# The last thirty weight granules of a decoder layer, fetched in one transfer each or in two of 64 partitions

## The chip, the cores and the metric

The kernel runs on the eight cores of one Trainium2 chip, as one program per core. Nothing passes between the cores: each computes 32 of the 256 rows of the output and reads all the weights itself. The time is that of the slowest core, in microseconds (us), as the device counts it. One die holds cores 0 to 3, the other cores 4 to 7.

## The reference, cut to what matters

The reference is one layer of a decoder on 256 tokens of width 2048, all in float32. The changed transfers bring weights of the last of its three parts, the feed-forward network:

```python
hf = rmsnorm(x, g[5])
gate, up = jnp.split(hf @ w_gate_up[l], 2, axis=-1)     # 2048 -> 2 x 5632
y = (jax.nn.silu(gate) * up) @ w_down[l]                # 5632 -> 2048
x = x + rmsnorm(y, g[6])
```

Ahead of it stand a mixing part (dilated attention on 8 heads beside a gated linear recurrence on 8 heads, one input and one output projection) and a cross-attention into 256 memory rows.

## The kernel before

Each core holds its 32 rows as small stationary operands of TensorE (32 columns wide, four of them side by side in the array) and lets the weights pass as the moving operand. So each weight is read once from the device memory by each core. The weights come as 276 **granules**, `stream` in the code, numbered g from 0 to `G_END - 1` = 275. A granule is 128 partitions by 2048 float32, 1024 KB (8 KB per partition); the 32 granules of the last third of gate and up (`w_gu_last`, g = 216 to 247) have 1536 float32 per partition, 768 KB. The order at the end is: gate and up of the last third (216 to 247), then the down projection, in 16 granules (248 to 263) and 12 granules (264 to 275).

All but three of them pass through a ring of 11 buffers in SBUF, `ring`, each with its own semaphore `granule_landed[i]`. SyncE (SP) issues the transfers one after the other in the order of the stream. Before each it waits for two things: that TensorE has used what was in the buffer (`granule_used`, 11 granules back), and, at L317, that the granule `on_the_way(g)` places earlier has landed. `on_the_way` so sets how many granules are on the way when one has just been issued: 4 as a rule, 5 for `w_gu_last`, and 3 for the last ten. The last granule is cut in two by columns (L323: three quarters of the columns, then one quarter), over all 128 partitions both times.

TensorE takes the granules in the same order: `granule(g)` waits for the landing, and `project` issues four matmuls with it (they show as eight instructions, since float32 takes two passes). In the down projection (L370) `keep_busy` adds three matmuls of 128x256 on constants (L681) behind each granule from g = 252 to 273; their result is not used. Behind the last granule (L704) come the sum of squares, the normalization and the output's two stores.

Of the kernel before, what the change touches and what calls it, by code (L numbers as in the profile page):

```python
# [25 lines left out]

CORES = 8
P = 128
D = 2048
SEQ = 256  # L30
OWN = SEQ // CORES
PAST = SEQ - OWN
TILES = P // OWN
KT = SEQ // P
DC = D // P
NB = D // TILES
BC = NB // P
OUT_HALVES = (slice(0, NB // 2), slice(NB // 2, NB))
# [3 lines left out]
HEAD_GROUPS = HEADS // TILES  # L42
CROSS_DH = D // TILES
HG_WIDTH = HEADS * DH
# [12 lines left out]
DMA = 16  # L57
RING = 11
SPARE = 3
GRANULE = D  # L60

# [15 lines left out]
G_GU = (G_CO + DC, G_CO + DC + 2 * DC, G_CO + DC + 4 * DC + TILES * 4)  # L77
G_DOWN = (G_GU[1] + 2 * DC, G_GU[2] + 2 * DC, G_GU[2] + 2 * DC + TILES * 4)
G_END = G_DOWN[2] + TILES * 3
SPARE_AT = G_AV  # L80
FILLERS = 3
FILLED = range(G_END - 24, G_END - 2)

# [22 lines left out]

def on_the_way(g):

    if G_END - g <= 10:
        return 3  # L110
    return 5 if G_GU[2] <= g < G_DOWN[1] else 4


def trunk(nc, d, beta_dram, out):
    ctx = ExitStack()
    with ctx:
        def sb(name, shape, dt=F32):
            return ctx.enter_context(nc.sbuf_tensor(name, shape, dt))

        def sem(name):  # L120
            return ctx.enter_context(nc.semaphore(name))


        ring = sb("ring", [P, RING, GRANULE])
        rows = sb("rows", [P, KT, D])
        h_t = sb("h_t", [P, DC, SEQ])
        wide = sb("wide", [P, D])
        wide_t = sb("wide_t", [P, DC, P])
# [63 lines left out]
        granule_landed = [sem(f"granule_landed{i}") for i in range(RING)]  # L192
        spare_landed = [sem(f"spare_landed{i}") for i in range(SPARE)]
        last_landed = [sem("first_part_landed"), sem("second_part_landed")]
        granule_used = sem("granule_used")
        x_landed = [sem(f"x_landed{t}") for t in range(KT)]
        mem_landed = [sem(f"mem_landed{t}") for t in range(KT)]
# [85 lines left out]
        ring_order = [g for g in range(G_END) if g not in aside]  # L283
        ring_at = {g: n for n, g in enumerate(ring_order)}

        @block.sync
        def _(sp):
            for t in range(KT):
                sp.dma_start(rows[:, t, :], d["x_rows"][t]).then_inc(x_landed[t], DMA)
            for g, source in enumerate(stream):  # L290
                if g == G_CQ:

                    sp.wait_ge(rows_summed, 4 * BC)
                    for t in range(KT):
                        sp.dma_start(rows[:, t, :], d["mem_rows"][t]).then_inc(mem_landed[t], DMA)

                    sp.wait_ge(decay_scored, HEAD_GROUPS)
                    sp.dma_start(g_row_mem, d["g_mem"]).then_inc(g_mem_landed, DMA)
                if g == SPARE_AT:

                    sp.wait_ge(decay_scored, HEAD_GROUPS)
                    for n, later in enumerate(aside):
                        sp.dma_start(spare[:, n, :], stream[later]).then_inc(spare_landed[n], DMA)
                if g == GAINS_AT:

                    sp.wait_ge(scores_done, HEAD_GROUPS)
                    sp.dma_start(gain_in, d["gain_rows"][:, 0:GAIN_HG * NB]).then_inc(gain_landed, DMA)
                if g in aside:
                    continue
                n = ring_at[g]  # L310
                if n >= RING:

                    sp.wait_ge(granule_used, ring_order[n - RING] + 1)
                if n >= RING > on_the_way(g):

                    at, turn = (n - on_the_way(g)) % RING, (n - on_the_way(g)) // RING
                    sp.wait_ge(granule_landed[at], DMA * (turn + 1))  # L317
                if g < G_END - 1:
                    sp.dma_start(ring[:, n % RING, 0:source.shape[-1]], source).then_inc(granule_landed[n % RING], DMA)  # L319
                    continue  # L320

                for part, landed in zip(LAST_PARTS, last_landed):
                    sp.dma_start(ring[:, n % RING, :].rearrange("p (j n) -> p j n", j=TILES)[:, :, part],  # L323
                                 source.rearrange("p (j n) -> p j n", j=TILES)[:, :, part]).then_inc(landed, DMA)
            sp.wait_ge(res_ready, 3)
            sp.dma_start(out[:, OUT_HALVES[0]], res[:, OUT_HALVES[0]]).then_inc(out_stored, DMA)
            sp.wait_ge(out_stored, 2 * DMA)

        @block.tensor
        def _(pe):  # L330
            def granule(g):
                if g in aside:
                    pe.wait_ge(spare_landed[g - aside[0]], DMA)
                    return spare[:, g - aside[0], :]
                n = ring_at[g]
                pe.wait_ge(granule_landed[n % RING], DMA * (n // RING + 1))
                return ring[:, n % RING, :]

            def tile(to, j, n=NB, at=0):
# [26 lines left out]
            def project(to, operand, g, first, last):  # L366

                w = granule(g)
                for j in range(TILES):
                    mm = nc.tensor.matmul(tile(to, j), operand, w[:, j * NB:(j + 1) * NB], start=first, stop=last)  # L370
                mm.then_inc(granule_used, 1)

            def project_heads(to, operand, g, first, last):

                w = granule(g)
                for j in range(TILES):
                    mm = nc.tensor.matmul(tile(to, j), operand[:, OWN * j:OWN * (j + 1)], w[:, j * NB:(j + 1) * NB],  # L377
                                          start=first, stop=last)
                mm.then_inc(granule_used, 1)
# [67 lines left out]
            def output_gate(k):  # L447

                w = granule(G_GATE[k])
                for i in range(2):  # L450
                    c = 2 * k + i
                    for j in range(TILES):
                        at = (i * TILES + j) * HEAD_GROUPS * DH
                        mm = nc.tensor.matmul(tile(big[3], j, HEAD_GROUPS * DH), h_t[:, c, PAST:SEQ],
                                              w[:, at:at + HEAD_GROUPS * DH], start=c == 0, stop=c == DC - 1)
                mm.then_inc(granule_used, 1)
# [118 lines left out]
            for k in range(DC):  # L575
# [3 lines left out]
                g = k // TILES  # L579
# [3 lines left out]
                if GAINS_DUE <= k < GAINS_DUE + GAIN_HG:  # L583
                    n = k - GAINS_DUE
# [24 lines left out]
            for c in range(DC):  # L609
                j, i = divmod(c, BC)  # L610
# [38 lines left out]
            for c in range(DC):  # L649
                j, i = divmod(c, BC)  # L650
# [27 lines left out]
            def keep_busy():  # L678

                for _ in range(FILLERS):  # L680
                    nc.tensor.matmul(big[3][:, 0:SEQ], ident, ones[:, :], start=True, stop=True)  # L681
# [652 lines left out]
```

## Time and profile before

| | us |
|---|---|
| median of 3 runs (lowest to highest) | 856.97 (856.92 to 858.15) |
| the profiled execution's own time | 858.66 |
| its span on the slowest core (core 3) | 856.9 |
| spans of the other cores | 853.9 to 856.0 |
| busy time of TensorE's matmuls in the span | 623.3 |

The span runs from the first to the last instruction of a core. The views name an engine, a line of the kernel (L319), the tile written and the tile read, the count, and microseconds. "SPq" is SyncE's queue, where transfers are issued. PEclk is the clock granted to TensorE as a part of its full speed. The DMA share is the mean busy share of the core's 16 DMA engines.

### The profile page before, as it was taken

The numbers are of one execution on the slowest core, as the hardware profiler recorded it, in microseconds if no ns is written. First come the engines' busy times: TensorE is split into PE (matmuls) and PEld (weight loads), VectorE is DVE, ScalarE is ACT, GpSimd is POOL, SyncE is SP. The second block draws the span as 40 slices with busy tenths as digits, with TensorE's granted clock in tenths as the row PEclk, the third lists the DMA queues.
The fourth block names the chain that finished last, engine by engine and source line by source line (L and its number), as shares of the span: only waits on it lengthen the run. The fifth ranks groups of instructions, "written<-read, shape, count | busy, mean of one in ns | idle before, by whom it ended". The sixth has DMA issues, their size and how long they took to land.

```text
span 856.9 us, 8514 instructions; the slowest of 8 cores (853.9 to 856.9 us)
## 1 busy us (share of the span) xinstructions
PE 623.3 (73%) x3727; PEld 232.2 (27%) x3727; DVE 74.0 (9%) x146; ACT 66.5 (8%) x129; POOL 2.8 (0%) x14
## 2 busy tenths in 40 slices
PE   4998889996778755966556556656666666667997
PEld 1565657892111211711011000100000010002443
DVE  2200264220011100100010000000000000000000
ACT  3200131210030100100010000000000000000000
POOL 1000000000000000000000000000000000000000
PEclk9999999997557678975555555555555555556887
DMA  8999999999999999999999999999999999999997
GB/s 272 341 350 337 332 343 341 344 324 341 338 347 329 344 340 344 327 341 346 346 325 344 336 348 335 346 327 350 343 337 336 346 336 337 338 327 336 343 311 242
DMA packets 42109, 286.41 MB, mean 334 GB/s; under 512 B 4746, under 2 KB 6355, under 8 KB 10452
## 3 DMA queue, kind: packets, MB, share of 16 engines
q1 hardware_dynamic: 41386, 285.41, 98.4%
q8 instruction: 29, 0.48, 0.2%
q10 hardware_dynamic: 688, 0.47, 0.2%
q14 instruction: 6, 0.05, 0.0%
HBM read 285.34 MB, written 0.26 MB: 333 GB/s over the span
## 4 chain that ended last, share of the span: by engine, by line
DMA 98%; SPq 1%; issue 0%; PE 0%; ACT 0%; DVE 0%; DVEq 0%
DMA ring<-in_w_gu 23%; DMA ring<-in_w_down 16%; DMA ring<-in_w_gu_last 10%; DMA ring<-in_w_q 8%; DMA ring<-in_w_cq 6%; DMA ring<-in_w_cv 6%; DMA ring<-in_w_ck 6%; DMA ring<-in_w_co 6%; DMA ring<-in_w_out 4%; DMA ring<-in_w_av 4%; DMA ring<-in_w_gz 3%; DMA ring<-in_w_hv 3%; DMA ring<-in_w_k 3%; SPq L319 1%; PE bank L704 0%
## 5 line engine op out<-in xcount | busy, mean ns | idle before, releaser
L674 PE MATMUL bank<-ring,early 128*32 128x512 f32 (+1 forms) x768 | 166.5, 963 | 98.7 <-DMA ring<-in_w_gu 72.7
L370 PE MATMUL bank<-ring,early 128*32 128x512 f32 x600 | 120.7, 899 | 53.1 <-DMA ring<-in_w_down 25.8
L674 PEld LDWEIGHTS bank<-ring,early 128*32 128x32 f32 x768 | 19.7, 139 | 242.3 <-DMA ring<-in_w_gu 168.1
L471 PE MATMUL bank<-h_t,ring 128*128 128x256 f32 x256 | 59.1, 390 | 6.3 <-DMA ring<-in_w_f 6.3
L471 PEld LDWEIGHTS bank<-h_t,ring 128*128 128x128 f32 x256 | 49.2, 195 | 18.2 <-DMA ring<-in_w_f 8.2
L370 PEld LDWEIGHTS bank<-ring,early 128*32 128x32 f32 x600 | 14.8, 130 | 139.8 <-DMA ring<-in_w_down 59.6
L681 PE MATMUL bank<-ones,consts 128*128 128x256 f32 x132 | 41.0, 456 | 0.0
L399 PE MATMUL bank<-att_t,rows 128*128 128x128 f32 x320 | 37.0, 276 | 1.5 <-DVE att_t L965 0.6
L399 PEld LDWEIGHTS bank<-att_t,rows 128*128 128x128 f32 x320 | 36.3, 192 | 2.3 <-DVE att_t L965 0.8
L377 PE MATMUL bank<-ring,early 128*32 128x512 f32 x128 | 21.0, 739 | 19.1 <-DMA ring<-in_w_ck 18.4
L681 PEld LDWEIGHTS bank<-ones,consts 128*128 128x128 f32 x132 | 27.1, 220 | 26.1 <-issue 22.6
L370 PE MATMUL bank<-ring,mix_t 128*32 128x512 f32 x104 | 24.1, 1019 | 10.5 <-DMA ring<-in_w_out 10.5
L377 PE MATMUL bank<-ring,wide_t 128*32 128x512 f32 x128 | 21.7, 798 | 10.2 <-DMA ring<-in_w_cv 10.2
L950 ACT ACTIVATE early<-bank 128x512 f32<-128x512 f32 (+1 forms) x3 | 1.7, 561 | 302.1 <-PE bank L674 302.1
L1207 DVE TENSOR_TENSOR early<-bank,early 128x512 f32<-128x512 f32 (+1 forms) x3 | 1.9, 647 | 256.1 <-ACT early L950 256.1
L386 PE MATMUL bank<-h_t,wide_t 128*128 128x256 f32 x96 | 23.4, 394 | 0.0
L999 DVE TENSOR_TENSOR early<-bank,gains 128x512 f32<-128x512 f32 x3 | 2.1, 691 | 216.1 <-ACT q_rows L757 216.1
L386 PEld LDWEIGHTS bank<-h_t,wide_t 128*128 128x128 f32 x96 | 18.3, 197 | 5.9 <-issue 3.6
L370 PE MATMUL bank<-ring,h_t 128*32 128x512 f32 x128 | 15.0, 597 | 0.0
L348 PE MATMUL bank<-consts,rows 128*128 128x128 f32 x64 | 11.6, 328 | 3.9 <-DVE rows L1027 3.1
L364 PE MATMUL bank<-early,ones 1*128 1x512 f32 x16 | 14.4, 1034 | 0.0
L757 ACT ACTIVATE q_rows<-bank 128x512 f32<-128x512 f32 (+1 forms) x5 | 2.3, 468 | 125.8 <-PE bank L704 70.2
(148 smaller groups left out, 290.0 us busy)
## 6 DMA issues: line engine op xcount, KB each, us to landing
ring<-in_w_gu SPq DMA_DIRECT2D x64, 1024.0 KB, 12.4
ring<-in_w_down SPq DMA_DIRECT2D x43, 1024.0 KB, 12.1
ring<-in_w_gu_last SPq DMA_DIRECT2D x32, 768.0 KB, 11.7
ring<-in_w_q SPq DMA_DIRECT2D x16, 1024.0 KB, 15.0
ring<-in_w_cq SPq DMA_DIRECT2D x16, 1024.0 KB, 12.5
ring<-in_w_ck SPq DMA_DIRECT2D x16, 1024.0 KB, 12.3
ring<-in_w_cv SPq DMA_DIRECT2D x16, 1024.0 KB, 12.3
ring<-in_w_co SPq DMA_DIRECT2D x16, 1024.0 KB, 12.2
```

What stands on the lines that cost most here:

```text
L319: sp.dma_start(ring[:, n % RING, 0:source.shape[-1]], source).then_inc(granule_landed[n % RING], DMA)
L348: mm = nc.tensor.transpose(turned[at][:, n * P:(n + 1) * P], source, ident)
L364: return nc.tensor.matmul(to, ones[0:1, 0:P], rhs, start=start, stop=stop)
L370: mm = nc.tensor.matmul(tile(to, j), operand, w[:, j * NB:(j + 1) * NB], start=first, stop=last)
L377: mm = nc.tensor.matmul(tile(to, j), operand[:, OWN * j:OWN * (j + 1)], w[:, j * NB:(j + 1) * NB], start=first, stop=last)
L386: mm = nc.tensor.matmul(to[:, 0:SEQ], wide_t[:, c, :], h_t[:, c, :], start=c == 0, stop=c == DC - 1)
L399: mm = nc.tensor.matmul(big[n][:, i * P:(i + 1) * P], rows[:, t, c * P:(c + 1) * P], att_t[:, g % 2, t * P:(t + 1) * P], start=t == 0, sto ...
L471: mm = nc.tensor.matmul(big[1 + h % 2][:, 0:SEQ], w[:, c * P:(c + 1) * P], h_t[:, c, :], start=c == 0, stop=c == DC - 1)
L674: mm = nc.tensor.matmul(tile(to[half], k, width), op_t[:, i, OWN * j:OWN * (j + 1)], w[:, k * width:(k + 1) * width], start=c == 0, stop=c ...
L681: nc.tensor.matmul(big[3][:, 0:SEQ], ident, ones[:, :], start=True, stop=True)
L757: nc.scalar.activation(scratch, source, ACT.Square, accum_out=to_col).then_inc(squared, 1)
L999: nc.vector.tensor_tensor(tmp, y, gains[:, k, :], ALU.mult).then_inc(post_scaled, 1)
```

## The change

The 29 granules g = 246 to 274 (`HALVED`) no longer come as one transfer each. Each comes as two: partitions 0 to 63, and partitions 64 to 127, with the rows of the source that belong to them. The two use different semaphores, and TensorE waits for both. The rule for what is on the way is counted in halves there: 8 halves for g = 246 to 255, 7 for 256 to 265, 6 for 266 to 275. Before, it was 5 granules for 246 and 247, 4 for 248 to 265, and 3 from 266 on. SP now has such a wait ahead of each half. The last granule is cut as before.

```diff
+HALVED = range(G_END - 30, G_END - 1)
 def on_the_way(g):
-    if G_END - g <= 10:
-        return 3
     return 5 if G_GU[2] <= g < G_DOWN[1] else 4
+def halves_on_the_way(g):
+    if G_END - g <= 10:
+        return 6
+    return 7 if G_END - g <= 20 else 8
...
+            def half_landed(m):
+                n, upper = divmod(m, 2)
+                if upper and ring_order[n] in HALVED:
+                    sp.wait_ge(upper_landed[n % RING], uppers[ring_order[n]])
+                else:
+                    sp.wait_ge(granule_landed[n % RING], DMA * (n // RING + 1))
...
-                if n >= RING > on_the_way(g):
+                if g in HALVED or g == G_END - 1:
+                    half_landed(2 * n - halves_on_the_way(g))
+                elif n >= RING > on_the_way(g):
                     at, turn = (n - on_the_way(g)) % RING, (n - on_the_way(g)) // RING
                     sp.wait_ge(granule_landed[at], DMA * (turn + 1))
+                if g in HALVED:
+                    sp.dma_start(ring[0:HALF, n % RING, 0:source.shape[-1]], source[0:HALF]).then_inc(granule_landed[n % RING], DMA)
+                    half_landed(2 * n + 1 - halves_on_the_way(g))
+                    sp.dma_start(ring[HALF:P, n % RING, 0:source.shape[-1]], source[HALF:P]).then_inc(upper_landed[n % RING], DMA)
+                    continue
...
                 pe.wait_ge(granule_landed[n % RING], DMA * (n // RING + 1))
+                if g in uppers:
+                    pe.wait_ge(upper_landed[n % RING], uppers[g])
```

## Rows read from the trace of the kernel before

**Rows 1.** The page: busy shares and rates in 40 slices, and the queue of SP.
```profile
PE   4998889996778755966556556656666666667997
PEclk9999999997557678975555555555555555556887
DMA  8999999999999999999999999999999999999997
GB/s 272 341 350 337 332 343 341 344 324 341 338 347 329 344 340 344 327 341 346 346 325 344 336 348 335 346 327 350 343 337 336 346 336 337 338 327 336 343 311 242
...
q1 hardware_dynamic: 41386, 285.41, 98.4%
```

**Rows 2.** The chain that ended last: shares, then its last steps (start us, us, what).
```profile
DMA 98%; SPq 1%; issue 0%; PE 0%; ACT 0%; DVE 0%; DVEq 0%
...
832.68 9.47 DMA ring<-in_w_down
...
842.22 8.12 DMA ring<-in_w_down
850.34 0.04 issue
850.38 1.31 PE bank L704 x16
```

**Rows 3.** SP in order of time from 739 us: start us, us, engine, line, what, count.
```profile
739.75 14.73 SPq L319 DMA_DIRECT2D ring<-in_w_gu_last  x7
758.39 81.68 SPq L319 DMA_DIRECT2D ring<-in_w_down  x27
842.22 1.36 SPq L323 DMA_DIRECT2D ring<-in_w_down  x2
```

**Rows 4.** Line 319 from 730 us on (ns min/median/max), line 317, and SP's waits.
```profile
L319 SPq DMA_DIRECT2D ring<-in_w_down x27: 327/328/328, 758.4 to 839.7; - x27
...
DMA to landing us min/median/max: 7.7/11.6/13.6
...
L317 SPq EVENT_SEMAPHORE  x39: 17/17/17, 730.3 to 842.2; - x39
...
SPq L317 <- DMA ring<-in_w_down: 109.7, 40, 6.1
...
SPq L319 <- PE bank L370: 1.1, 4, 0.4
```

**Rows 5.** Core 3 by windows: us, busy (count) of PE to POOL, clock, DMA share, GB/s.
```profile
500.00:560.00 60.00, 37.61 (x160) 4.57 (x156) 0.69 (x1) 1.19 (x2) 0.00 (x0) 0.51 1.00 342
...
680.00:740.00 60.00, 39.45 (x204) 5.78 (x204) 0.69 (x1) 0.00 (x0) 0.00 (x0) 0.50 1.00 337
780.00:800.00 20.00, 18.92 (x91) 8.71 (x87) 0.00 (x0) 0.49 (x1) 0.00 (x0) 0.81 1.00 344
...
810.00:820.00 10.00, 9.50 (x47) 4.25 (x43) 0.00 (x0) 0.00 (x0) 0.00 (x0) 0.81 0.96 320
820.00:830.00 10.00, 10.00 (x46) 5.12 (x47) 0.00 (x0) 0.00 (x0) 0.00 (x0) 0.81 1.01 320
830.00:840.00 10.00, 9.98 (x49) 4.59 (x52) 0.00 (x0) 0.00 (x0) 0.00 (x0) 0.81 0.98 323
840.00:850.00 10.00, 9.95 (x50) 4.18 (x42) 0.00 (x0) 0.00 (x0) 0.00 (x0) 0.81 0.95 328
...
315.00:316.00 1.00, 1.00 (x8) 0.00 (x0) 0.00 (x0) 0.00 (x0) 0.00 (x0) 0.50 1.11 401
```

**Rows 6.** One granule and its fillers on TensorE, core 3, then core 0's last granules.
```profile
833.66 1.26 PE L370 MATMUL bank<-ring,early 128*32 128x512 f32 x8
834.85 1.39 PEld L681 LDWEIGHTS bank<-ones,consts 128*128 128x128 f32 x6 [1.03 <-issue]
834.85 1.86 PE L681 MATMUL bank<-ones,consts 128*128 128x256 f32 x6
836.64 0.17 PEld L370 LDWEIGHTS bank<-ring,early 128*32 128x32 f32 x8 [0.40 <-issue]
...
844.93 1.06 PE L370 MATMUL bank<-ring,early 128*32 128x512 f32 x8 [0.96 <-DMA ring<-in_w_down]
```

**Rows 7.** Packets of the stream in 440 to 620 us and in 680 to 740 us.
```profile
q1 hardware_dynamic: 8411, 61.27, 99.8%
...
q1 hardware_dynamic: 3596, 20.16, 100.0%
```

More of the change, by code:

```diff
@@ L28 @@
 P = 128
+HALF = P // 2
 D = 2048
@@ L107, in on_the_way @@
 def on_the_way(g):
+    return 5 if G_GU[2] <= g < G_DOWN[1] else 4
+def halves_on_the_way(g):
     if G_END - g <= 10:
-        return 3
-    return 5 if G_GU[2] <= g < G_DOWN[1] else 4
+        return 6
+    return 7 if G_END - g <= 20 else 8
 def trunk(nc, d, beta_dram, out):
@@ L194, in trunk @@
         last_landed = [sem("first_part_landed"), sem("second_part_landed")]
+        upper_landed = [sem(f"upper_landed{i}") for i in range(RING)]
         granule_used = sem("granule_used")
@@ L284, in trunk @@
         ring_at = {g: n for n, g in enumerate(ring_order)}
+        uppers, turns = {}, [0] * RING
+        for g in ring_order:
+            if g in HALVED:
+                turns[ring_at[g] % RING] += 1
+                uppers[g] = DMA * turns[ring_at[g] % RING]
         @block.sync
         def _(sp):
+            def half_landed(m):
[4 more added lines that the diff above has]
+                    sp.wait_ge(granule_landed[n % RING], DMA * (n // RING + 1))
             for t in range(KT):
@@ L313, in _ @@
                     sp.wait_ge(granule_used, ring_order[n - RING] + 1)
-                if n >= RING > on_the_way(g):
+                if g in HALVED or g == G_END - 1:
+                    half_landed(2 * n - halves_on_the_way(g))
+                elif n >= RING > on_the_way(g):
                     at, turn = (n - on_the_way(g)) % RING, (n - on_the_way(g)) // RING
                     sp.wait_ge(granule_landed[at], DMA * (turn + 1))
+                if g in HALVED:
+                    sp.dma_start(ring[0:HALF, n % RING, 0:source.shape[-1]], source[0:HALF]).then_inc(granule_landed[n % RING], DMA)
+                    half_landed(2 * n + 1 - halves_on_the_way(g))
+                    sp.dma_start(ring[HALF:P, n % RING, 0:source.shape[-1]], source[HALF:P]).then_inc(upper_landed[n % RING], DMA)
+                    continue
                 if g < G_END - 1:
```

## Prediction

> **What bounds the kernel now.** I read the page first. The row of DMA shares is at 9 from the second slice to the last but one, the rate is 325 to 350 GB/s in nearly all slices, and SP's queue alone has 98.4% of the sixteen engines' span [rows 1]. The chain of waits says the same: 98% of it is DMA, and its last steps are transfers of `w_down`, each released by the landing of an earlier one, until TensorE's last sixteen instructions start at 850.38, 0.04 us behind the last landing [rows 2]. What follows is 6.5 us to the end of the span (856.9), with no weight transfer in it. So the stream of weights sets the end, and the time is bytes by rate. SP in order of time [rows 3] and its waits [rows 4] show that the issue itself is no limit: 40 waits of `w_down` sum to 109.7 us, 2.7 us each, while an issue takes 0.33 us. TensorE is close behind. On core 3 a granule with its fillers comes every 2.98 us (833.66 to 836.64) at a clock of 0.81, and a granule of 1 MiB lands every 1.049 MB / 344 GB/s = 3.05 us in 780 to 800 [rows 5, 6]. It catches up before the end, since its last work waits for a landing.
>
> **What the change touches.** 29 granules, 27 of 1024 KB and two of 768 KB, so 27 + 1.5 = 28.5 granules' worth, about the last 90 us of the stream. No byte is added or removed. Part by part:
>
> *Issues and waits on SP.* 29 more issues at 0.33 us and 29 more waits at 0.02 us [rows 4] are 0.35 x 2 = 0.7 us of SP per granule where a granule takes 3.05 us. SP has 2.7 us idle per granule, so this costs 0. Behind the new wait, for the half 8, 7 or 6 places back, stand only the upper half, the next granules and the output's store; the landing that it asks for is never later than what the next whole granule would have asked for. Were SP's cover gone, it would be 29 x 0.35 = 10 us.
>
> *The second wait on TensorE.* 29 waits; the nearest row is SP's semaphore wait of 17 ns, so 0.5 us in all if nothing hid them. TensorE's last work waits for the DMA, so I take 0. One wait of TensorE's own could be as long as the 0.44 us that starts its sequence at L370 (0.40 idle in rows 6), but that is spent already.
>
> *More transfers for the same bytes.* A price per transfer can be had from the two sizes in the stream. In 500 to 560 us, 1024 KB transfers run at 342 GB/s (3.066 us each); in 680 to 740, 768 KB ones at 337 (0.786 / 337 = 2.334 us each) [rows 5]. If time is bytes / R + c, the difference of 0.262 MB takes 0.732 us, so R = 358 GB/s and c = 0.14 us: 29 more transfers would be at most 4 us. The engines were at a share of 1.00 in both stretches, a difference of 1.5% between windows of the same kind is usual (rows 1 has slices of 325 and of 350), and the packets of a stretch number 8411 for 61.27 MB and 3596 for 20.16 MB, with the small ones among them [rows 7]. Below nothing it can't be. I take 0.5 us and keep 0 to 4.
>
> *The depth.* For g = 248 to 255 and from 266 on the same bytes are on the way as before. For 246 and 247 it is 4 granules instead of 5 small ones (3.75 granules' worth against about 4), and for 256 to 265 it is 3.5 instead of 4. With 3 on the way the DMA share was still 1.01, 0.98 and 0.95 in the last three windows, with 320, 323 and 328 GB/s [rows 5]. So 3.5 should not starve the engines. If it took the rate of the 3-deep windows (323) for ten granules, it would cost 10 x (3.25 - 3.05) = 2 us. The other way round, the three windows and the one before them lie 17 GB/s below 340; over 40 us that is 0.68 MB, 2.0 us, which a finer gate could win back at most. I take 0 and keep -2 to +2.
>
> *Which partitions a transfer writes.* This is the part that I take to decide. Now each of the sixteen engines has 8 of a granule's 128 rows, and all 128 partitions are written in one go. A half has 64 rows, so 4 per engine, and all sixteen engines write to one half of the partitions. Is the way into the memory per engine, or per group of partitions? If it is per engine, nothing changes. If it is per group, sixteen engines that work on lower halves share the ways that eight had, and only when some are on a lower and others on an upper half is the full width used. The trace of before has no transfer of 64 partitions in the stream, so I bound it. The lower end is 0. For the upper end I need the rate of one way: in the best microsecond that I read, the core took in 401 GB/s [rows 5], so a sixteenth is at least 25 GB/s, and half the ways give 200 GB/s: 1.049 MB / 200 = 5.24 us per granule instead of 3.05. With all engines in step the whole time that is 28.5 x 2.19 = +62 us. They are not in step: up to eight halves are queued, each engine goes through its own share, and an engine that is delayed (a mean rate of 340 against 401 at best says that they often are) falls behind by itself. With the two engines of one way at unrelated places, they are on the same side half of the time: (3.05 + 5.24) / 2 = 4.15 us per granule, +1.10, or +31 us. Part of it comes back: the eight cores slow together, the device memory is asked for less, and an engine alone on its way then runs nearer to its best, 1.049 / 401 = 2.61 us: (2.61 + 5.24) / 2 = 3.93 us, +0.88, or 28.5 x 0.88 = +25 us. In the last ten granules, with fewer halves queued, the engines can't stand as far apart and are in step more of the time, which pulls up again. I take +25 and keep +8 to +50 as this case's own range (8 if the engines fall into opposite halves two thirds of the time and more, or a queue on the way evens it out).
>
> Why this value and not 0: the Trainium skill, "SBUF — State Buffer", section "Door 1: The DMA port swizzle", says that partitions 0 to 63 reach only the eight even ports of sixteen and 64 to 127 the eight odd ones, about 27 GB/s each, and gives 196 GB/s for a 1 MiB transfer to 64 partitions against 328 to 128. "DMA: Bandwidth & Descriptors", section "Rules for kernel authors", advises against two transfers to disjoint partition halves. As an estimate by the first page, eight ports at 27.2 GB/s carry 218 GB/s, 4.81 us per granule in step, 3.94 us half in step, about +25 us. No run here shows the rule; the trace only shows an average below the rate at which it would bind with all sixteen ports.
>
> *TensorE behind a slower stream.* At 3.9 us per granule and 2.98 us of work it waits about a quarter of the time. If the clock falls from 0.81 to 0.5 for it, the last sixteen instructions take 1.31 x 0.81 / 0.5 = 2.1 us, +0.8. On core 0, whose eight matmuls take 1.06 us against core 3's 1.26, waits of 0.96 us stand in the same stretch [rows 6], so waits of this size go with the higher clock. I take 0 and keep 0 to 1.
>
> **Sum.** 0 + 0 + 0.5 + 0 + 25 + 0, rounded to +25. The profiled execution took 858.66 us, of which 856.9 is the span; the sum puts it at 883.7 with a span of 882. It lay 1.7 above the median of the runs, so against the median, 856.97, the forecast is 882. All eight cores do the same, so the slowest stays within 1 or 2 us of the others.
>
> **The rivals.**
>
> *The way is per engine, and the cut changes nothing.* For it: bytes, engines and depth are the same, and the share of 1.00 says that the engines were never short of work. Against it: nothing in the rows. Time: 857, the small terms cancelling.
>
> *The finer gate wins (the other side).* One mechanism: in the last forty microseconds the rate is 320 to 328 instead of about 340, as each new granule waits until the slowest engine has ended a whole older one. With halves the gate opens twice per granule, so the fast engines get work earlier. If it decides everywhere from g = 256 on, it wins the 2.0 us above: 855.0. It decides only if two engines on one side don't hinder each other. Against it: a share of 0.95 to 1.01 leaves at most 2 us of idle engines.
>
> *Only the price of transfers and of the depth.* 29 x 0.14 = 4 us, or 2 us from a shallower queue, or some of both: about 860. For it: the two rates of rows 5. Against it: the shares of 1.00.
>
> *In step.* All engines on the same side most of the time, since SP lets a half go only when an old half has landed in whole: +35 to +62 us, 892 to 919. For it: the queue shrinks to six halves. Against it: queues of four granules are long beside four rows. This is the upper part of the forecast's mechanism.
>
> That the change doesn't do what it says I exclude nearly: 29 x 2 issues will stand in SP's queue.
>
> **Chances and range.** The forecast's mechanism, with its own range 865 to 907, 0.56 (of it 0.10 above 895); nothing changes 0.22; the finer gate 0.10; the small prices 0.12, a third of it within 0.2%. A change of 0.2%, 1.7 us, is about what a measurement of this kernel tells from none. Faster is the finer gate but for 0.01 that falls short of the bound, 0.09; same is 0.22 + 0.04 + 0.01 = 0.27; slower is 0.56 + 0.08 = 0.64. The range must hold the case in which nothing changes, so it is 855.5 to 895, with some 0.06 below and 0.12 above.
>
> **What would show it.** Right: windows of 770 us and on show 240 to 290 GB/s at a DMA share still near 1.00 (the engines busy but slow), all cores alike; a granule every 3.7 to 4.4 us on TensorE; issue to landing of a half 15 us and more at eight on the way; the chain of waits still DMA, with its last landing about 25 us later and 6.5 us behind it as before. If the share falls below 0.9, the gate starves the engines, and the depth term was wrong. If the rate stays at 320 to 344, the mechanism is false and the time lies within 2 us of 857; if it is 335 or more in the last 40 us, the finer gate works. Before 750 us nothing should differ.

## The result, and the profile after

The changed kernel takes 907.46 us (median of 4 runs, 906.05 to 909.28) against 857.56 (4 runs) for the kernel before on the same chip: 1.058 times as long, 95% interval 1.0567 to 1.0593, or +49.9 us. The forecast was 882, with 855.5 to 895 as its range. The direction was right and the size half of what came.

The page of the changed kernel, its two rows by 40 slices (22.7 us each) that answer to [rows 1], and the queue of SP (packets, MB, share of sixteen engines):

```profile
DMA  9999999999999999999999999999999999999995
GB/s 285 347 349 333 339 345 343 326 343 341 343 324 345 342 347 329 342 342 344 328 344 343 341 333 342 347 339 329 341 345 326 341 343 246 215 219 220 220 220 135
...
q1 hardware_dynamic: 41850, 285.41, 98.3%
```

Up to the 33rd slice (750 us) nothing differs. Then the rate falls to 215 to 220 GB/s and stays there, while the row of DMA shares still says 9: the engines are busy all the time and slow. By windows on the slowest core (core 1), and then on core 7 (columns as in [rows 5]):

```profile
680.00:740.00 60.00, 37.97 (x204) 5.68 (x204) 0.69 (x1) 0.00 (x0) 0.00 (x0) 0.56 1.00 336
780.00:860.00 80.00, 52.45 (x218) 22.53 (x218) 0.00 (x0) 0.49 (x1) 0.00 (x0) 0.73 1.02 219
```

```profile
780.00:860.00 80.00, 54.90 (x291) 25.69 (x288) 0.00 (x0) 0.49 (x1) 0.00 (x0) 0.93 1.02 279
```

At 219 GB/s a granule takes 1.049 MB / 219 = 4.79 us, against 3.05 before. Over 28.5 granules' worth that is 28.5 x 1.74 = 49.6 us, which is all of the loss. The cores differ as they don't before:

```profile
core 0: 893.6 us, clock 0.699
core 1: 907.3 us, clock 0.681
core 2: 902.0 us, clock 0.699
core 3: 894.0 us, clock 0.716
core 4: 904.1 us, clock 0.707
core 5: 902.4 us, clock 0.701
core 6: 901.5 us, clock 0.696
core 7: 879.5 us, clock 0.695
```

Core 7 escapes half of the loss, with 279 GB/s in those 80 us; the other six lie between 225 and 239, and the time is that of core 1. Which core escapes changes from one execution to the next (in another it is core 1, at 873.7 us). The chain of waits that ended last, on core 1, answers to [rows 2]:

```profile
875.00 14.25 DMA ring<-in_w_down
889.25 0.02 issue
889.27 0.02 SPq L308
889.28 0.03 issue
889.31 11.65 DMA ring<-in_w_down
900.96 0.04 issue
901.00 1.19 PE bank L735 x16
```

It is the chain of before with longer links: three granules on the way took 8.1 to 9.5 us to land, now six halves take 14.2. Behind the last landing stand 6.3 us, as before (6.5). SP's queue (L343 issues the lower halves, L345 the upper ones), answering to [rows 4]:

```profile
L343 SPq DMA_DIRECT2D ring<-in_w_down x27: 465/466/466, 760.9 to 884.5; - x27
...
DMA to landing us min/median/max: 13.2/16.6/19.1
```

An issue of a half takes 0.47 us where one of a whole granule took 0.33. With two per 4.8 us this is hidden, but it isn't what the prediction carried over.

### The profile page after: what moved, and what is told of

Same layout as the page of the kernel before. It is cut to its first block, busy times and chain, and to the rows that moved or that the text cites. A ratio compares the mean times of both kernels' runs of the same rounds, so it can differ in the third digit from the quotient of the medians.

```text
span 907.3 us, 8570 instructions; the slowest of 8 cores (879.5 to 907.3 us)
## 1 busy us (share of the span) xinstructions
PE 648.0 (71%) x3727; PEld 253.7 (28%) x3727; DVE 74.2 (8%) x146; ACT 66.9 (7%) x129; POOL 2.8 (0%) x14
## 4 chain that ended last, share of the span: by engine, by line
DMA 74%; PE 23%; DVE 1%; issue 1%; ACT 0%; SPq 0%; ACTq 0%; DVEq 0%
DMA ring<-in_w_gu 22%; DMA ring<-in_w_down 21%; DMA ring<-in_w_gu_last 8%; PE bank L502 8%; DMA ring<-in_w_cq 6%; DMA ring<-in_w_co 5%; DMA ring<-in_w_ck 5%; PE bank L430 4%; PE bank L417 3%; DMA ring<-in_w_cv 3%; DMA ring<-in_w_out 3%; PE bank L401 2%; PE bank L558 2%; PE bank L379 2%; PE bank L485 1%; PE bank L395 1%
## 5 line engine op out<-in xcount | busy, mean ns | idle before, releaser
L502 PE MATMUL bank<-h_t,ring 128*128 128x256 f32 x256 | 68.9, 437 | 0.0
L502 PEld LDWEIGHTS bank<-h_t,ring 128*128 128x128 f32 x256 | 55.7, 220 | 15.3 <-issue 5.9
L712 PE MATMUL bank<-ones,consts 128*128 128x256 f32 x132 | 47.4, 511 | 0.0
L430 PE MATMUL bank<-att_t,rows 128*128 128x128 f32 x320 | 40.1, 291 | 1.1 <-DVE att_t L996 0.6
L430 PEld LDWEIGHTS bank<-att_t,rows 128*128 128x128 f32 x320 | 39.5, 206 | 1.9 <-DVE att_t L996 0.8
L712 PEld LDWEIGHTS bank<-ones,consts 128*128 128x128 f32 x132 | 31.1, 251 | 28.5 <-issue 23.5
L417 PE MATMUL bank<-h_t,wide_t 128*128 128x256 f32 x96 | 26.4, 433 | 0.0
L401 PE MATMUL bank<-ring,mix_t 128*32 128x512 f32 x104 | 17.2, 775 | 3.7 <-DMA ring<-in_w_out 3.7
L401 PE MATMUL bank<-ring,h_t 128*32 128x512 f32 x128 | 17.5, 682 | 0.0
L379 PE MATMUL bank<-consts,rows 128*128 128x128 f32 x64 | 13.7, 373 | 3.6 <-DVE rows L1058 3.1
```

The source lines that it names most:

```text
L379: mm = nc.tensor.transpose(turned[at][:, n * P:(n + 1) * P], source, ident)
L417: mm = nc.tensor.matmul(to[:, 0:SEQ], wide_t[:, c, :], h_t[:, c, :], start=c == 0, stop=c == DC - 1)
L430: mm = nc.tensor.matmul(big[n][:, i * P:(i + 1) * P], rows[:, t, c * P:(c + 1) * P], att_t[:, g % 2, t * P:(t + 1) * P], start=t == 0, sto ...
L502: mm = nc.tensor.matmul(big[1 + h % 2][:, 0:SEQ], w[:, c * P:(c + 1) * P], h_t[:, c, :], start=c == 0, stop=c == DC - 1)
```

## The experiments

Ratios are to the kernel before on the same chip, with 95% intervals. The chips differ: the kernel before takes 868.9 us on the two of e1 to e4, e13 and e14, and 855.6 and 855.9 on the two of e5 to e12.

### One cut at a time: columns, even and odd partitions, one half alone

**e1_columns.** The same 58 issues, waits and depths, cut by columns:

```diff
-sp.dma_start(ring[0:HALF, n % RING, 0:source.shape[-1]], source[0:HALF])
+sp.dma_start(ring[:, n % RING, 0:source.shape[-1] // 2], source[:, 0:source.shape[-1] // 2])
```

> The two halves of each of the 29 granules are cut by columns (1024 of 2048, or 768 of 1536, each over all 128 partitions); issues, waits and depths are those of the changed kernel. Theory A, the loss is that a transfer writes only one side of the partitions: it goes away, 857 us plus up to 3 for 29 more transfers. Rival B, the loss is the number of transfers, the new waits or the depths: 900 to 910 us, as the changed kernel, with a granule every 4.8 us.

Measured: 877.31 us, ratio 1.0101 (1.0076 to 1.0125), +8.5 us. Five sixths of the loss are gone, so it is not the number of transfers or the waits. What stays is more than theory A allowed; e3 has as many transfers and doesn't have it, so it belongs to this cut (rows of 4 KB in place of 8, and twice as many). On core 0:

```profile
765.00:775.00 10.00, 7.12 (x40) 0.83 (x32) 0.00 (x0) 0.00 (x0) 0.00 (x0) 0.50 0.92 225
800.00:850.00 50.00, 40.31 (x228) 19.73 (x224) 0.00 (x0) 0.00 (x0) 0.00 (x0) 1.00 1.00 320
```

The rate dips soon after the cut begins and is 320 GB/s in the later window, but the dips come back: over 765 to 850 us the mean is 306 GB/s, with slices of 2 us down to 144. What makes them is open.

**e3_even_odd.** The same number of partitions per transfer, on both sides of the memory:

```diff
-sp.dma_start(ring[0:HALF, ...], source[0:HALF])
+sp.dma_start(ring[0:P:2, ...], source[0:P:2])
...
-sp.dma_start(ring[HALF:P, ...], source[HALF:P])
+sp.dma_start(ring[1:P:2, ...], source[1:P:2])
```

> Each of the 29 granules comes as its 64 even partitions and then its 64 odd ones, so both transfers have 64 partitions of 8 KB and reach over all of the partitions; all else as in the changed kernel. Theory A, what counts is which partitions a transfer reaches: 857 to 865 us if all ways are evenly used at each moment, up to 885 if the engines of one transfer still meet two by two. Rival D, a transfer of 64 partitions (four rows per engine) is slow by its shape: 907 us.

Measured: 868.91 us, ratio 1.0002 (0.9991 to 1.0014). Core 3, 790 to 830 us:

```profile
790.00:830.00 40.00, 34.26 (x186) 16.56 (x182) 0.00 (x0) 0.00 (x0) 0.00 (x0) 0.97 1.00 342
```

342 GB/s, as before the cut. Rival D, the shape, falls; this run alone doesn't yet say whether the partitions written or the rows read matter. It also prices what else the change does: 29 more transfers, the waits and the finer gate together are between -0.8 and +1.2 us.

**e2_lower_only.** The upper halves are left out (half the weights of those granules never arrive), with 8, 7 and 6 lower halves on the way:

```diff
-half_landed(2 * n - halves_on_the_way(g))
+half_landed(2 * (n - halves_on_the_way(g)))
 sp.dma_start(ring[0:HALF, ...], source[0:HALF]).then_inc(granule_landed[n % RING], DMA)
-half_landed(2 * n + 1 - halves_on_the_way(g))
-sp.dma_start(ring[HALF:P, ...], source[HALF:P]).then_inc(upper_landed[n % RING], DMA)
```

> The upper halves of the 29 granules are left out (TensorE uses what the buffer held before), the lower halves stay, with 8, 7 and 6 of them on the way; so half the bytes of 28.5 granules, 14.9 MB. Theory A, one side takes 217 GB/s at most: a half lands every 2.42 us, 69 us for all, 19 less than the 88 us of the kernel before: about 838 us. Rival C, one side is as fast as both and the loss comes from changing between the sides: 340 GB/s, 44 us, about 813 us, or somewhat more where TensorE's 2.6 to 3.0 us per granule with its fillers then sets the pace (820 to 838: so the rate while halves are on the way decides, 217 or 340 GB/s, not the time alone).

Measured: 856.19 us, ratio 0.9885 (0.9829 to 0.9941); core 7:

```profile
780.00:810.00 30.00, 28.16 (x143) 10.52 (x144) 0.17 (x1) 1.37 (x2) 0.00 (x0) 0.80 1.02 208
```

One side alone takes 208 GB/s with sixteen busy engines (206 to 208 on all eight cores). Rival C, that the changing of sides costs, falls. The time itself missed theory A's 838 us: on this chip the kernel before takes 868.9, and the saving was 12.7 us in place of 19. The important thing stands in the comparison: both sides in turn gave 219 on the slowest core, only 5% more than one, 225 to 239 on six others and 279 on core 7.

### Written or read? And is it the side?

e3 changed both the partitions written and the rows read, so the addresses in the device memory were still a rival.

**e9_far_side** and **e10_near_side.**

```diff
# e9: written as in the change, read as in e3
-ring[0:HALF, ...], source[0:HALF]      ring[HALF:P, ...], source[HALF:P]
+ring[0:HALF, ...], source[0:P:2]       ring[HALF:P, ...], source[1:P:2]
# e10: written as in e3, read as in the change
-ring[0:HALF, ...], source[0:HALF]      ring[HALF:P, ...], source[HALF:P]
+ring[0:P:2, ...], source[0:HALF]       ring[1:P:2, ...], source[HALF:P]
```

> Reads the even and the odd rows of each granule in the device memory, but writes them to partitions 0 to 63 and 64 to 127 (the rows land in other partitions than the reference needs). Theory A, the written partitions decide: ratio 1.055, 217 to 236 GB/s. Rival L, the addresses read decide (64 neighbouring rows of 8 KB are slow to read, every second row isn't): ratio 1.00, 340 GB/s.

> The counterpart: reads rows 0 to 63 and 64 to 127, as the changed kernel does, but writes them to the even and to the odd partitions. Theory A: ratio 1.00, 340 GB/s. Rival L: ratio 1.055, 217 to 236 GB/s.

In e10 too the rows land in other partitions than the reference needs. Measured: e9 906.23 us, ratio 1.058 (1.0562 to 1.0599); e10 856.81 us, ratio 1.0012 (1.0003 to 1.0022). The slowest core of e9, then that of e10:

```profile
780.00:860.00 80.00, 52.45 (x227) 23.72 (x223) 0.00 (x0) 0.49 (x1) 0.00 (x0) 0.77 1.02 220
```

```profile
780.00:830.00 50.00, 42.73 (x233) 20.61 (x226) 0.00 (x0) 0.00 (x0) 0.00 (x0) 0.97 0.99 343
```

The written partitions decide; what the read side can have is at most 0.2%, the end of e10's interval.

**e11_middle_only.** As e2, with partitions 32 to 95:

```diff
-sp.dma_start(ring[0:HALF, ...], source[0:HALF])
+sp.dma_start(ring[32:96, ...], source[32:96])
```

> As e2_lower_only, with one transfer of 64 neighbouring partitions per granule, but partitions 32 to 95 in place of 0 to 63 (the rest of each granule is left out). Theory A, the limit is between partitions 0 to 63 and 64 to 127 and not in 64 partitions as such: the rate of the halves is 300 GB/s or more where the queue is full, and the stretch is 44 us long or set by TensorE (ratio 0.95 to 0.98, below e2_lower_only's 0.9885). Rival D, 64 neighbouring partitions are slow wherever they lie: 207 GB/s, ratio 0.9885.

Measured: 833.96 us, ratio 0.9745 (0.9729 to 0.9762); core 4:

```profile
770.00:780.00 10.00, 10.00 (x58) 4.91 (x57) 0.00 (x0) 0.00 (x0) 0.00 (x0) 1.00 1.00 311
```

64 neighbouring partitions again, and 311 GB/s where e2 had 208, with TensorE busy for all ten microseconds. So it isn't 64 partitions as such; what is slow is a transfer that stays on one side of 64. (Of the two sides, only 0 to 63 was run by itself.)

**e6_last_ten.**

```diff
-HALVED = range(G_END - 30, G_END - 1)
+HALVED = range(G_END - 10, G_END - 1)
```

> Only the last nine granules but the very last (g = 266 to 274) are halved, with 6 halves on the way; before them all is as in the kernel before. Theory A, a fixed loss of rate while halves run (4.84 against 3.08 us per granule): 9 x 1.76 = +16 us, ratio 1.018. Rival I, the engines need time to fall in step (some tens of us), and 28 us are too short: +8 us or less, with 260 GB/s or more in the first 15 us of the halves.

Measured: 873.52 us, ratio 1.0207 (1.0192 to 1.0222), +17.7 us for nine granules, 2.0 each. Slowest core, before and within the halves:

```profile
790.00:810.00 20.00, 15.99 (x92) 7.45 (x92) 0.00 (x0) 0.00 (x0) 0.00 (x0) 1.00 1.00 345
820.00:850.00 30.00, 21.70 (x88) 10.27 (x86) 0.00 (x0) 0.00 (x0) 0.00 (x0) 0.78 1.03 221
```

The low rate is there at once; it needs no time to build up, and rival I falls.

### Why 219 and not 265?

The prediction let the two sides overlap half of the time. These runs try to bring that overlap about.

**e4_shift**, **e5_shift_late** and **e14_shift_four** are to give some engines four rows of extra work and the others none (no row shows which engines got it): e4 ahead of g = 246, e5 ahead of g = 255, e14 as e5 with `i:16:4` (four partitions for four engines).

```diff
+if g == HALVED[0]:                     # e5, e14: HALVED[0] + 9
+    for i in range(4):
+        sp.dma_start(rows[i:32:4, 0, :], d["mem_rows"][0][i:32:4]).then_inc(shift_landed, DMA)
```

> As the changed kernel, but ahead of the first half four transfers of 8 partitions each (8 KB per partition, 256 KB in all, data that nothing uses) are issued, which should give four rows of work to eight of the sixteen engines and none to the other eight. Theory A2, the engines go in step, two to a way, and keep their distances: shifted by four rows they stand on opposite sides, the rate is 300 GB/s and more, and the time 860 to 872 us. Rival E, a half has only half of the width whatever the distances: 908 us, 217 GB/s. Rival F, distances don't last: it begins at 300 GB/s and falls to 220 within some tens of us, 880 to 900 us.

> As e4_shift, but the four transfers of 8 partitions stand ahead of g = 255, when the halves have run for some 45 us and the engines' distances are fixed. Theory A2 with pairs made of one engine of the first eight and one of the last eight: from there on 300 GB/s and more instead of 217, 20 us less than the changed kernel. Rival A3, the engines that share a way are both among the first eight, or distances of eight engines against eight don't matter: 217 to 225 GB/s all the way, 1 to 2 us more than the changed kernel.

> As e5_shift_late, with four transfers of 4 partitions each ahead of g = 255, so that four engines get four rows of extra work and the others none. If the ways are shared between the first four and the next four engines (theory P), half of the engines write opposite to their partners from 800 us on: 250 GB/s and more, or idle engines (a share below 0.95). If they are shared among neighbours, or if any distance leaves the common pace as it is (rival A3): 217 to 230 GB/s at a share of 1.0 all the way.

Measured: e4 916.96 us, ratio 1.0551 (1.0532 to 1.0571); e5 908.91 and e14 918.62, one run each, beside 855.57 and 868.9 for the kernel before. The slowest cores of e5 and of e14, ahead of the shift and behind it:

```profile
770.00:790.00 20.00, 8.19 (x37) 1.01 (x34) 0.56 (x1) 1.77 (x2) 0.00 (x0) 0.50 1.02 218
810.00:860.00 50.00, 36.03 (x146) 17.85 (x146) 0.00 (x0) 0.00 (x0) 0.00 (x0) 0.78 1.02 218
```

```profile
770.00:790.00 20.00, 7.31 (x40) 1.12 (x40) 0.56 (x1) 1.77 (x2) 0.00 (x0) 0.50 1.02 222
810.00:860.00 50.00, 34.46 (x146) 16.30 (x146) 0.00 (x0) 0.00 (x0) 0.00 (x0) 0.77 1.02 224
```

218 and 218, 222 and 224, and 221 on e4's slowest core: no shift brings anything back on the slowest cores. In e5 the extra rows did run, as core 7 falls to 156 and 180 GB/s in 794 to 798 us, and behind them the old rate is back at once. So either the distance between the engines doesn't last, or it doesn't matter. Theory A2 missed in e4 and e5, and theory P in e14.

**e7_deep.**

```diff
 def halves_on_the_way(g):
-    if G_END - g <= 10:
-        return 6
-    return 7 if G_END - g <= 20 else 8
+    return 14
```

> As the changed kernel, with 14 halves on the way throughout instead of 8, 7 and 6, so that no engine runs out of work when the halves begin. Theory G, what lines the engines up is that the fast ones come to the end of the queue and then start a half together: here they don't, and the rate is 240 to 300 GB/s, the ratio to the kernel before 1.02 to 1.04. Rival H, the shared way lines them up by itself: 217 to 235 GB/s from 15 us on, ratio 1.055.

Measured: 901.7 us, ratio 1.0552 (1.0527 to 1.0577). Its slowest core, then its fastest:

```profile
780.00:860.00 80.00, 52.88 (x238) 23.26 (x238) 0.00 (x0) 0.49 (x1) 0.00 (x0) 0.80 1.02 234
```

```profile
780.00:860.00 80.00, 58.68 (x305) 27.74 (x305) 0.00 (x0) 0.49 (x1) 0.00 (x0) 0.94 1.02 288
```

A queue nearly twice as deep helps two cores a lot (spans of 873.7 and 875.6) and the slowest hardly. In the other three executions the fastest cores end at 863.3, 858.2 and 870.3 us, the best of them some 6 us above the mean core of the kernel before on this chip, so on a single core nearly full overlap is possible; and the mean of the eight spans is 882.5 to 889.5 against 897.2 to 899.1 for the changed kernel, on a chip where the kernel before is 2 us slower. The engines were busy all the time (a share of 1.02), and yet the slowest cores stay at 231 to 234 GB/s. So running dry is not what holds them there. The expectation of theory G missed in the ratio and in three of the eight cores; in the other five the rate was 240 to 288. That depth has no part in the loss isn't shown.

**e12_quarters.** Four transfers of 32 partitions, with two more rows of semaphores (`third_landed`, `fourth_landed`) waited for beside the others:

```diff
+sp.dma_start(ring[0:32, ...], source[0:32])        # then, as the first half's second part:
+sp.dma_start(ring[64:96, ...], source[64:96])
 half_landed(2 * n + 1 - halves_on_the_way(g))
+sp.dma_start(ring[32:64, ...], source[32:64])
+sp.dma_start(ring[96:128, ...], source[96:128])
```

> Each granule in four transfers of 32 partitions, in the order 0 to 31, 64 to 95, 32 to 63, 96 to 127, so that an engine changes sides after two rows and not after four; bytes and depth as in the changed kernel. Theory M, the loss is as large as it is because most engines are less than one half's time (four rows) apart and so write to one side together: with two rows they are spread over both sides, the rate rises to 260 GB/s and more, ratio 1.02 to 1.035. Rival H, sharing keeps the engines in step whatever the length: 217 to 235 GB/s, ratio 1.055.

Measured: 892.47 us, ratio 1.0426 (1.0396 to 1.0456), between the two theories. The slowest core:

```profile
780.00:860.00 80.00, 50.19 (x261) 22.90 (x257) 0.00 (x0) 0.49 (x1) 0.00 (x0) 0.92 1.02 246
```

The sides overlap a little more, 246 GB/s in place of 219 on the slowest core, short of the 260 that theory M asked for. Shorter turns may be the reason; but here each wait is also followed by two transfers, one to each side, and no run separates the two.

**e13_two_queues.** The upper halves are issued from GpSimd's queue:

```diff
+for g in HALVED:                       # on GpSimd
+    n, source = ring_at[g], stream[g]
+    pool.wait_ge(granule_used, ring_order[n - RING] + 1)
+    half_landed(pool, 2 * n + 1 - halves_on_the_way(g))
+    nc.gpsimd.dma_start(ring[HALF:P, ...], source[HALF:P]).then_inc(upper_landed[n % RING], DMA)
```

> The same 58 transfers to partitions 0 to 63 and 64 to 127 with the same waits, but the upper halves are issued by GpSimd, which is idle, and only the lower ones by SP; each DMA engine then has both kinds before it at the same time. Theory A with the order of the queue (all engines are on one side because one queue brings them the sides one after the other): the rate goes back to 300 GB/s and more, ratio 1.00 to 1.02. Rival N, a transfer of one side costs twice the time whatever runs beside it: 217 to 235 GB/s, ratio 1.055.

Measured: 913.87 us, ratio 1.0507 (1.0461 to 1.0553). Slowest core, 780 to 860 us, its window, and then its two queues (packets, MB, share):

```profile
780.00:860.00 80.00, 49.10 (x215) 20.17 (x211) 0.56 (x1) 2.26 (x3) 7.65 (x15) 0.73 1.01 222
```

```profile
q0 software_dynamic: 1352, 8.85, 50.7%
q1 hardware_dynamic: 1349, 8.85, 50.3%
```

The engines now had lower and upper halves before them at once and moved 8.85 MB of each, and the sum is still 222 GB/s. So it is not the order of one queue that keeps the sides apart. But they did not move them side by side. In this run the queue tells the side of each packet: q0 writes the upper partitions, q1 the lower ones. Core 6 in 781 to 784 us, then in 820 to 821:

```profile
q0 software_dynamic: 90, 0.61, 98.7%
q1 hardware_dynamic: 4, 0.02, 3.6%
```

```profile
q1 hardware_dynamic: 25, 0.20, 94.5%
q0 software_dynamic: 3, 0.02, 8.0%
```

Counted over 780 to 860 us from the packet records, thirteen or more of the some sixteen rows under way belong to one side for 77% of the time on core 6 (222 GB/s), and for 39% on core 4, the fastest (248). Engines that chose their side at random would be so for about 2% (an estimate: sixteen tosses of a coin). So the engines gather on one side by themselves, also with two queues. That is half of the answer. The other half: on core 6, the rows that had on average at most five rows on their side still took 598 ns (median of 106), against 633 for those with fourteen or more, and 309 for the usual row before the change. The changed kernel has one queue, and its packets don't tell the side; that it does the same is inferred: its rows on core 1 take 618 ns (median), those of e13's core 6 611.

### A tighter gate on the good cut

**e8_tight.** e3 with 6 halves on the way for the last twelve granules but six, and 5 for these.

```diff
-    if G_END - g <= 10:
-        return 6
+    if G_END - g <= 6:
+        return 5
+    if G_END - g <= 12:
+        return 6
```

> Even and odd partitions as in e3_even_odd, with 8, then 7 (g = 256 to 263), 6 (264 to 269) and 5 halves on the way for the last six. Theory J, the rate at the end is set by the device memory and a tighter gate only leaves engines idle: ratio 1.000 to 1.003. Rival K (the finer gate of the prediction), the engines end closer together: ratio 0.997 to 0.999.

Measured: 855.86 us, ratio 1.0003 (0.9993 to 1.0012). The finer gate is worth nothing that can be measured, and no version here beats the kernel before.

## Why the prediction was right or wrong

- **What bounds the kernel** held: all of the +49.9 us is in the stream, 28.5 x 1.74 = 49.6, and the end behind the last landing kept its length (6.3 us against 6.5).
- **Issues, waits, more transfers, the depth**: taken at 0, 0, 0.5 and 0, with 0 to 4 kept for the transfers and -2 to +2 for the depth. e3 puts the sum of them within -0.8 to +1.2. The price of 0.14 us per transfer, drawn from windows that differ by 1.5%, was noise, as suspected. Two numbers in it were wrong with little harm. A half's issue takes 0.47 us, not 0.33. And the depth at g = 246 and 247 was read the wrong way round: all that is on the way there has 768 KB, so 5 granules were 3.75 granules' worth and 4 are 3.0, a fall and not a small rise. It shows where the halves begin: in 750 to 760 us the eight cores of e10 are at a DMA share of 0.90 to 0.98 and 288 to 320 GB/s, those of the kernel before at 0.99 to 1.05 and 326 to 347. The first line is core 2 of e10, the second core 3 of the kernel before:

```profile
750.00:760.00 10.00, 6.52 (x36) 0.81 (x32) 0.00 (x0) 0.00 (x0) 0.00 (x0) 0.50 0.96 297
```

```profile
750.00:760.00 10.00, 7.13 (x40) 0.81 (x32) 0.00 (x0) 0.00 (x0) 0.00 (x0) 0.50 1.02 340
```

With 14 halves on the way (e7) the share there is 1.00 to 1.03. As an estimate it costs 1 us: on the mean of the cores, 302 GB/s against 337 over 10 us are 0.35 MB, and e10 as a whole lies 0.3 to 1.9 us above the kernel before. The range of the depth term, -2 to +2, holds it.
- **Which partitions a transfer writes** was named as the part that decides, and it does: e2, e3, e9, e10 and e11 together leave only that. Its in-step end, 5.24 us per granule from half of 401 GB/s, held the measured 4.79.
- **The step that failed** is the one behind it: "They are not in step", and "With the two engines of one way at unrelated places, they are on the same side half of the time". From it came 4.15 us per granule and, with a part given back, 3.93; measured are 4.79 on the slowest core, and on seven of the eight never under 4.1 (256 GB/s, core 0 late in the stretch). The term for partitions was +25 and is +50. What the runs showed in its place: the engines gather on one side (77% of the time with thirteen or more rows of sixteen on it, on the slowest core of e13, and by its row times the changed kernel does the same), and a row on the emptier side is hardly faster. The rows ahead of the prediction held nothing on how the engines stand to each other, and I took the mean of the two ends where the trace gave no ground for any overlap at all. The Trainium skill, "SBUF — State Buffer", section "Can I just issue two DMAs to hit both halves?", has two concurrent transfers, one at partition 0 and one at partition 64, at only 6% above a single one. The slowest core agrees, 219 against the 208 of e2, 5% more; the others got 8 to 15% more and core 7 34%, so here it holds for the core that sets the time. I had used what the Trainium skill says of one side and not what it says of two.
- **The giving back**, that engines run nearer to their best as the eight cores slow together, is not seen on the slowest cores: their rate stays near that of one side, and on core 1 no row of 8 KB in 780 to 860 us took under 522 ns, against 309 before. No run tests it by itself.
- **The slowest core**: "All eight cores do the same" missed. They lie 28 us apart (879.5 to 907.3), and the metric takes the worst. At core 7's pace, 279 GB/s, a granule takes 3.76 us, and the kernel would have come out near the forecast (core 7 ends at 879.5). That would have been luck: the mechanism of the overlap would be as little known.
- **The rivals.** "In step" (892 to 919) is the one that came in size, and the range ended at 895, inside of it. That the engines are mostly on one side together is what e13's packets show. The reason given for it, the gate of SP, is at most a part: with 14 halves on the way (e7) the slowest cores stay at 231 to 234 GB/s. "The finer gate wins" is refuted by e3 and e8, "the way is per engine" by e2 against e11, and "only the price of transfers" by e3.
- **One side's rate.** e2 has 208 GB/s for 64 partitions on one side against 340 for 128. The Trainium skill, "SBUF — State Buffer", section "Door 1: The DMA port swizzle", has 196 against 328 GB/s for 1 MiB, in agreement. 64 partitions from both sides ran at 342 GB/s (e3, even or odd), 343 (e10) and 311 (e11, 32 to 95), the latter with TensorE busy all the time. The Trainium skill, same page, section "Can I just issue two DMAs to hit both halves?", says that only a transfer over all 128 partitions reaches all sixteen ports; here the measurement decides, and a piece of 64 partitions from both sides gets the full rate.

**What stays open** is why the engines gather on one side, and why a row on the emptier side gains so little. The order of one queue is not the reason (e13), nor is running dry (e7). Sharing by two fixed engines, of which one could be moved to the other side, would have shown in e4, e5 or e14 if the extra rows shifted the engines that they were meant to shift, and if the distance lasted; neither is shown. What moved the rate were smaller pieces (e12) and, on some cores, a deeper queue (e7); core 7 of the changed kernel found a better state by itself. The times of single rows narrow it down: all engines are slow together. On core 7 of the changed kernel, 840 to 843 us, rows of 8 KB that start within the same 0.1 us take mostly the same time within a tenth, rising and falling between about 345 and 516 ns with a period of 1.67 us, the time of one half. On core 1, the slowest, they go between 528 and 645 ns with a period of 2.3 us; in e2, where all write one side, the usual row takes 639. On core 3 before the change the usual row takes 309 ns and the delayed ones stand alone. That fits something that all sixteen share, and not pairs; which thing, no run here shows.

## What to carry to other kernels

When a stream of weights is bound by its DMA engines, cut a transfer so that each piece still writes partitions on both sides of 64. Even and odd partitions cost nothing (ratios 1.0002, and 1.0003 with a tighter gate); a range across the middle, 32 to 95, ran at 311 GB/s by itself. Pieces of 0 to 63 and 64 to 127 in turn cost over a third of the rate on the slowest core (219 GB/s against 340), and there neither a deeper queue (234) nor a second queue (222) brings it back; pieces of 32 partitions bring back some (246). Where the trace shows a resource from one side only and two users of it are to overlap, the mean of full and no overlap is not a forecast: forecast by no overlap until a row shows some, let the range reach to that end, and forecast for the slowest of the cores. And a busy share of 1.00 says nothing of speed: read GB/s beside it.

## What was not expected of the hardware

- One side takes 208 GB/s with sixteen engines busy, and both sides in turn only 219 to 224 on the slowest cores, also when both are queued at once in two queues (222). Even then the engines mostly write one side together.
- Halves of rows, 4 KB instead of 8 KB over all 128 partitions, cost 1.0% (0.76 to 1.25%) of this kernel's time for 29 of 276 granules, with 225 GB/s in the ten microseconds from 765 us on core 0; even and odd rows of 8 KB cost nothing.
- The issue of a transfer of 64 partitions takes 0.47 us on SP (0.56 for some), against 0.33 for one of 128, with rows of 8 KB or of 4 KB (e1). One of 32 partitions takes 0.31 to 0.42 (e12).
- TensorE kept a granted clock of 0.73 to 0.80 through the slow stretch on the slowest cores of the changed kernel, e7, e9 and e13, with 49 to 53 us busy of 80; on core 7 it was 0.93. As it was not the bound, this cost nothing that can be seen in the time.
